# Weight units 21 to 26 each loaded in four transfers of 2 KB a partition, and units 24 to 26 issued behind earlier waits

**Profiler page.** One profiled execution on the slowest core, in us unless ns is written; L12 is line 12 of the kernel. 1 busy time (PEld: TensorE's weight loads), 2 busy tenths in 40 slices (PEclk: granted clock), 3 DMA queues, 4 the chain that ended last, 5 costly groups with the idle time before them and its releaser, 6 DMA issues.

```text
span 349.2 us, 5945 instructions; the slowest of 8 cores (341.9 to 349.2 us)
## 1 busy us (share of the span) xinstructions
PE 233.3 (67%) x2303; PEld 156.3 (45%) x2303; DVE 200.1 (57%) x638; ACT 97.7 (28%) x198; POOL 108.0 (31%) x117
## 2 busy tenths in 40 slices
PE   8999999999999794763333632336433244735984
PEld 6888888998777382430000310002220001613653
DVE  2662456869113085558775568765478765555542
ACT  2666227515302015110411110410112211412224
POOL 5642000650000024432334434335432334353301
PEclk9999999999999988785555675556965555585999
DMA  7999999999993889999999999999999999999910
GB/s 164 311 322 331 267 303 318 332 299 282 335 324 137 218 267 299 332 335 343 340 328 343 343 340 339 319 324 338 328 331 344 328 337 337 317 345 322 342 71 15
DMA packets 17115, 104.34 MB, mean 299 GB/s; under 512 B 2240, under 2 KB 3392, under 8 KB 5824
## 3 DMA queue, kind: packets, MB, share of 16 engines
q0 software_dynamic: 9504, 67.11, 57.3%
q1 hardware_dynamic: 7584, 36.85, 33.8%
HBM read 103.70 MB, written 0.26 MB: 298 GB/s over the span
## 4 chain that ended last, share of the span: by engine, by line
PE 44%; DMA 30%; DVE 17%; ACT 6%; issue 3%; DVEq 0%; POOLq 0%; ACTq 0%
DMA expert_row<-uv,expert 28%; PE bank L574 9%; DVE expert_row L1383 7%; PE bank L539 5%; PE bank L648 4%; PE bank L839 4%; PE bank L834 4%; PE bank L519 3%; DVE hit L1360 2%; PE bank L507 2%; PE bank L508 2%; PE bank L509 2%; ACT gelu L1054 2%; DVE diag L1388 2%; DMA gains_x_t_first_weights<-first 2%
## 5 line engine op out<-in xcount | busy, mean ns | idle before, releaser
L834 PE MATMUL bank<-expert_row,diag 128*32 128x256 f32 x512 | 60.3, 555 | 105.6 <-DVE diag L1388 103.8
L480 POOL DMA_INDIRECT expert_row<-uv,expert x62 | 75.3, 1214 | 165.6 <-PE bank L834 109.4
L1383 DVE SCALAR_TENSOR_TENSOR expert_row<-expert_row,xf 128x1024 f32<-128x1024 f32 x64 | 78.3, 1223 | 36.2 <-DMA expert_row<-uv,expert 35.8
L834 PEld LDWEIGHTS bank<-expert_row,diag 128*32 128x32 f32 x512 | 14.3, 131 | 144.9 <-issue 144.7
L1054 ACT ACTIVATE gelu<-acts,h_rstd 128x1 f32<-128x1 f32 x64 | 18.8, 294 | 155.7 <-DVE expert_row L1383 152.3
L1388 DVE TENSOR_SCALAR diag<-dup,gelu,gate 128x32 f32<-128x32 f32 x64 | 21.9, 342 | 31.0 <-ACT gelu L1054 30.5
L539 PE MATMUL bank<-w_raw,h_gained_t 128*32 128x256 f32 (+1 forms) x512 | 26.5, 353 | 0.5 <-DVE h_gained_t L1274 0.5
L539 PEld LDWEIGHTS bank<-w_raw,h_gained_t 128*32 128x32 f32 x512 | 18.1, 120 | 7.2 <-issue 1.8
L507 PE MATMUL bank<-w_high,xg_t_high 128*128 128x256 f32 x64 | 18.4, 288 | 0.0
L464 POOL TENSOR_SCALAR bias<-valid,bias_far 128x320 f32<-128x320 f32 x4 | 7.1, 1769 | 35.8 <-DMA bias<-bias_near 35.8
L508 PE MATMUL bank<-w_low,xg_t_high 128*128 128x256 f32 x64 | 18.1, 283 | 0.0
(11 more groups left out here) (251 smaller groups left out, 386.3 us busy)
## 6 DMA issues: line engine op xcount, KB each, us to landing
w_raw<-weights SPq DMA_DIRECT2D x25, 1024.0 KB, 14.6
x_t_first_weights<-first SPq DMA_DIRECT2D x7, 640.0 KB, 12.7
x_rows<-x SPq DMA_DIRECT2D x4, 512.0 KB, 19.4
w_ple<-w_ple SPq DMA_DIRECT2D x2, 512.0 KB, 13.4
keys_t<-keys_t SPq DMA_DIRECT2D x1, 1024.0 KB, 17.3
expert_row<-uv,expert POOLq DMA_INDIRECT x62
gains_x_t_first_weights<-first SPq DMA_DIRECT2D x1, 656.0 KB, 6.1
bias<-bias_near SPq DMA_DIRECT2D x1, 384.0 KB, 16.1
```

Source lines behind the costliest of these rows:

```text
L480: nc.gpsimd.indirect_dma_start(row[j % RING][:], None, ins["uv"], bass.IndirectOffsetOnAxis(ap=expert[:, j:j + 1], axis=0)).then_inc(s_row ...
L834: mm(acc[r // 2][quarter[q], 0:UC], diag[j % DIAGS][:], row[j % RING][:, D + q * UC:D + (q + 1) * UC], start=(j % SIDE_PAIRS == 0), stop=( ...
L1383: V_.scalar_tensor_tensor(out=u, in0=u, scalar=1.0, in1=XF[g][:], op0=ALU.mult, op1=ALU.mult, accum_out=acts[:, j:j + 1]).then_inc(s_dot, 1)
```

**Starting point.**

- time, median of 3 runs: 350.32 us (349.15 to 351.44)
- profiled execution, its own time: 350.9 us
- its span (core 1, the slowest): 349.2 us
- spans of cores 0 to 7: 345.0, 349.2, 346.8, 345.9, 341.9, 346.5, 346.7, 341.9 us
- granted clock, cores 0 to 7: 0.775 to 0.785
- busy: PE, DVE, POOL, ACT: 233.3, 200.1, 108.0, 97.7 us
- DMA: 104.34 MB, mean 299 GB/s
- of it software queue (gathers), hardware queue (the rest): 67.11 MB, 36.85 MB

**Reference program.**

```python
h = x
hn = rms_norm(h, norm_mix)
gq, gk, gv, glr, gog, aq, ak, av = jnp.split(hn @ w_in, SPLIT_POINTS, axis=-1)
h = h + jnp.concatenate([gla_group(...), band_attention(...)], axis=-1) @ w_out      # units 12 to 15
# peer_ffn, on rms_norm(h, norm_ffn):
    qh = (xb @ w_q).reshape(PEER_BLOCK, PEER_HEADS, 2, PEER_DK // 2)                 # units 16 to 23
    sc = jnp.einsum('thpd,hpnd->thpn', qh, subkeys)
    # top 16 of both halves, top 16 of their sums: e, gate
    act = jnp.einsum('thkd,td->thk', u_tab[e], xb)
    hid = gate * jax.nn.gelu(act, approximate=False)
    out = jnp.einsum('thk,thkd->td', hid, v_tab[e])
h = h + out
gate = jax.nn.sigmoid(rms_norm(h, norm_ple) @ w_ple_gate)                            # units 24 to 27
h = h + (p @ w_ple) * gate
return rms_norm(h, final_norm)
```

**Modification.** Units 21 to 26 are loaded by four transfers each, of two of the eight blocks of 128 rows, 2 KB a partition, where one transfer of 8 KB a partition stood. The semaphore counts of the places follow. Unit 24 no longer waits for `wo0`; it goes right behind unit 23. Units 25 and 26 wait for `gla_o` (the last reader of the two places that they take) in the place of `wo0`. Unit 27 is as before.

```diff
--- before.py
+++ after.py
@@ -74,6 +74,7 @@
 SPLITS = (U_AV, U_AV + 1)
 RAWS = {0: (U_AV, 20), 1: (1, 12, LAST), 2: (3, 13), 3: (5, 14), 4: (8, 21), 5: (9, 22), 6: (U_GV, 25), 7: (U_AV + 1, 18),
         8: (19,), 9: (U_GV + 1, 26), 10: (23,), 11: (24,), "row1": (16,), "row2": (17,), "row3": (15,)}
+PIECED, PIECES = range(21, LAST), 4
 PLACE = {n: place for place, units in RAWS.items() for n in units}
 
 G_MIX, G_FFN, G_PLE, G_FINAL = 0, ND, 2 * ND, 3 * ND
@@ -336,7 +337,10 @@
         return s_lo, SPLITS.index(n) + 1
 
     def raw_ready(n):
-        return s_raw[PLACE[n]], 16 * (RAWS[PLACE[n]].index(n) + 1)
+        return s_raw[PLACE[n]], raw_begun(n) + 16 * (PIECES if n in PIECED else 1)
+
+    def raw_begun(n):
+        return 16 * sum(PIECES if m in PIECED else 1 for m in RAWS[PLACE[n]][:RAWS[PLACE[n]].index(n)])
 
     tok = [slice(t * P, (t + 1) * P) for t in range(NT)]
 
@@ -359,6 +363,11 @@
         def _(sp):
             def unit(n):
                 sp.dma_start(raw[n][:].rearrange("p k n -> p (k n)"), ins["weights"][n]).then_inc(s_raw[PLACE[n]], 16)
+
+            def unit_in_pieces(n):
+                for k in range(0, ND, ND // PIECES):
+                    sp.dma_start(raw[n][:, k:k + ND // PIECES, :].rearrange("p k n -> p (k n)"),
+                                 ins["weights"][n][:, k * UC:(k + ND // PIECES) * UC]).then_inc(s_raw[PLACE[n]], 16)
 
             sp.dma_start(F0[:], ins["first"][:, 0:4 * ND + FIRST_W]).then_inc(s_first[0], 16)
             for d in range(1, ND):
@@ -402,15 +411,15 @@
                 sp.wait_ge(*ps.was_read(("score", h)))
             sp.dma_start(keys_t[:].rearrange("p u n -> p (u n)"), ins["keys_t"]).then_inc(s_keys, 16)
             sp.wait_ge(*ps.is_full("og0"))
-            unit(21)
+            unit_in_pieces(21)
             sp.wait_ge(*ps.is_full("og1"))
-            unit(22)
+            unit_in_pieces(22)
             sp.wait_ge(*ps.is_full(("ax", ND - 1)))
-            unit(23)
-            sp.wait_ge(*ps.is_full("wo0"))
-            unit(24)
-            unit(25)
-            unit(26)
+            unit_in_pieces(23)
+            unit_in_pieces(24)
+            sp.wait_ge(*ps.is_full("gla_o"))
+            unit_in_pieces(25)
+            unit_in_pieces(26)
             sp.wait_ge(*ps.is_full("wo1"))
             unit(LAST)
             for g in range(SIDES):
```

**Effect.** The edit hardly moved the run time (+0.29%).

| | before | after |
|---|---|---|
| time, median of 20 runs each | 350.36 us (348.4 to 351.4) | 351.03 us (349.8 to 353.0, and one of 360.3) |
| ratio to before, 95% interval | | 1.0029 (1.0015 to 1.0042) |
| profiled execution, its own time | 350.9 us | 350.1 us |
| spans of cores 0 to 7 | see above | 344.1, 346.7, 344.6, 348.4, 342.6, 348.3, 348.2, 343.7 us |
| first `mix_x` to first `x_rows` on TensorE, mean of 8 cores (shortest, longest) | 41.14 us (39.71, 43.52) | 41.55 us (39.71, 44.34) |

The change makes the kernel 0.29% slower, about 1.0 us. The two profiled executions happen to lie the other way round than the medians (350.9 before, 350.1 after), so a difference of a few tenths between single traces is not read as the effect of the change.

The account below looks back on a forecast made before the run. TensorE's chain was taken to bound the kernel up to the first gather (125 us), the DMA in the expert loop. 350.3 us less 2.0 us for the held fetch gave 348.3 us, range 345.5 to 351.2.

Parts of the forecast that it names:

- the 2 us of "issue" in the key scores: Round 0 key scores on core 1: a 2.00 us break, taken for an instruction fetch held up by units 24 to 26.
- the loop wants no earlier weights: Expert loop: the 9 us of transfers that move were not in its way, so moving them gives it little bandwidth.
- the step that failed: Key scores: with engines idle by 119 us and packets a quarter as long, most of core 1's 2.0 us goes.
- the sum: Whole kernel: 350.3 us less 2.0 us for the break in the key scores gives 348.3 us.
- the hole: DMA nearly idle from 108.8 to 115 us; claimed to take up any rate the split loses on 6 MB.
- the strongest way to the other side: Output projection or first queries: fetch collides earlier, short packets move more slowly, gap grows 1 to 2 us: 352 us.

**Why the prediction was wrong.**

**The cause of the loss.** Loading the weight units (1 MB each) in pieces of 2 KB a partition, which made the whole change 0.29% slower (351.03 us against 350.36). With the new waits alone, that is units 24 to 26 issued some 8 to 10 us earlier as single transfers, the kernel took 346.55 us against 347.35 (ratio 0.9988, 0.9970 to 1.0006); with the pieces alone, under the old waits, 349.35 us (ratio 1.0060, 1.0035 to 1.0085). Together they give 1.0029 (1.0015 to 1.0042). Kernels with the new waits and pieces for units 21 to 23 or 24 to 26 only were slower too (1.0037 and 1.0061).

**What the pieces do.** At 94 to 121 us a packet of 8 KB takes 0.309 us in the median and 0.390 in the mean (with the new waits alone), one of 2 KB 0.084 and 0.118 (with the whole change). Four short ones take 0.472 us, 21% more than one long one. From 96 to 107 us the DMA moved 246 GB/s in the mean of eight cores, against 315 both before and with the new waits alone. In one stream of units this adds up: with the new waits, unit 23 ends at 110.3 us in place of 107.6, and unit 26 at 122.7 in place of 118.0.

**Right: what the transfers hold up.** I read the 2 us of "issue" in the key scores as a fetch of instructions held by units 24 to 26. This was shown. With those three loads left out (the gate then computed with other weights), all eight cores ran the stretch from the first x product of the attention to the first rows of x in 39.71 us, without a gap; before, they took 41.14 in the mean and 43.52 at most. TensorE's instruction packet of 16 KB, wanted for the matmul behind the eleventh of the key scores, started at 109.5 to 114.3 us with the loads left out and at 110.2 to 119.8 us before. Before, on the four cores that had the gap it started at 118.4 to 119.8 us, and TensorE went on 1.3 to 1.5 us after it had ended; on the four without it the start was at 110.2 to 116.3 us. The Trainium skill, "Runtime: NRT & Kernel Launch", section "Instruction fetch mechanics", says that the sequencer fetches its program in blocks of 16 KiB, 256 instructions, through a DMA queue of its own, and that the cost is mostly hidden. The trace agrees on the size (18 packets of 16,384 B a core). The cost was hidden on all cores where no bulk was in flight; with bulk in flight up to 2.55 us of it stood open on some.

**Right: the loop wants no earlier weights.** Leaving out 3 MB saved 0.39% (0.21 to 0.57%), about the gap and no more, and putting the same 3 MB behind the first gather made the kernel 2.4% slower (355.07 us against 347.35), some 9.5 us over the kernel without them: 3.1 to 3.2 us for 1 MB, the rate of the loop. So they did not stand in the loop's way where they were, as single transfers. In pieces under the old waits they may have: 128 rows had been gathered 9.4 us after the first gather was issued, where it took 8.0 with the new waits alone.

**Wrong, the step that failed:** "With the engines idle by 119 us and the packets a quarter as long, most of it should go". In the sum, the 2.0 us that this step was to bring came to nothing clear of the noise (0.9988 with the new waits alone), and the split, which the sum put at nothing, cost about 2 us alone (1.0060). The step has three faults.

- The engines were not idle by 119 us. I took 3.1 us for 1 MB, the rate of 8 KB packets, and let the hole take up what the split costs. In fact the transfers ended at 120.5 to 123.7 us.
- The packet in question is wanted well before the matmul that lacks it. It started at 109.5 to 114.3 us when the DMA was free and at 116.8 to 119.2 us after the change. Moving the bulk to 103 to 122 us put it ahead of that packet on all eight cores, where before three cores (3, 4 and 7) had got theirs at 110 to 111 us in the empty hole. On those three the instruction packet before it had started by 106.8 us, on the other five at 107.8 us or later, so the transfers ahead of that earlier packet count too. Ending before 119 us was not the right aim: with the new waits alone the bulk did end at 118.0 us, and the packet still started only at 117.0 in the mean. What the two kernels without any gap had was no bulk from 110 to 121 us.
- The packets' length did not help the fetch. With the new waits the mean stretch was 40.40 us with 8 KB a partition and 41.55 with 2 KB, and the instruction packet in question started at 117.0 and 118.1 us in the mean. The Trainium skill, "DMA: Bandwidth & Descriptors", section "Queues, rings and completion order", says that a DMA engine takes turns between its queues and drains a whole packet, typically 9 to 17 descriptors, before it switches. An estimate from that page, with each transfer of 8 KB in the trace taken for one descriptor of 0.39 us, is 3.5 to 6.6 us for one turn. Before, on the cores with a gap, the instruction packet came 4 to 10 us later than with a free DMA, which is of that order or somewhat more; with 0.118 us for each 2 KB it would be 1.1 to 2.0 us, and of that relief the runs show nothing. The measurement decides.

**Right, but not taken as the likeliest:** the strongest way to the other side was that the fetch collides earlier, in the output projection, while the short packets run more slowly. The short packets did. The earlier collision came in part: up to the end of the output projection the cores lost 0.35 us in the mean after the change (27.92 us against 27.57), and the part with the key scores kept its length (13.63 against 13.57). A gap behind the 49th matmul of the output projection is on no core before; after the change it is on cores 1, 6 and 7 (0.12 to 0.40 us), with the new waits alone on four cores (0.43 to 1.22 us), with pieces for 24 to 26 up to 2.41 us. I took it for 352 us; it was 351.03.

**The size of the gain, too, was overdrawn.** I took the full 2.0 us of core 1. Without any gap the kernel gains 0.39%, 1.4 us. The gap falls on different cores in different executions, and the median of the slowest core does not carry all of the longest one.

**What stays open.** Why 2 KB packets take 21% more a byte is not told apart: in the median it is 9% (0.336 against 0.309 us for 8 KB), the rest are long ones. Nor was the length of the packets tried apart from the number of transfers, as each piece is a transfer of its own, issued one by one. Nor why the pieces of 24 to 26 alone cost as much as all of them: the end of the transfers (120.3 us) does not rank the kernels as the times do, and the start of the second instruction packet does so only roughly. The pieces alone have nearly the stretch of before (41.19 against 41.14 us) in the traces, yet are slower by 0.6%; those two traces come from different sets of runs (before took 350.36 us in one and 347.35 in the other). Against the new waits alone, on the same chip, the stretch is 0.8 us longer and the rows of the first gather come 1.9 us later (132.7 against 130.8 us), which is about the loss, but no run separates the two. Whether 4 KB a partition would do was not tried.

**What to carry to other kernels.**

A gap of "issue" on TensorE in the middle of one row of matmuls, always behind the same one, was here the mark of an instruction fetch; look at when its packet started and what bulk was ahead of it then, not at what is in flight when TensorE stops. Ahead of the gathers the 3 MB cost this kernel 1.4 us, by such a packet, and next to them their full time (9.5 us). Splitting the loads did not make room for others: the same bytes in 2 KB packets stayed in flight longer and cost about 2 us, while moving them brought no gain clear of the noise.

**What the hardware showed that was not expected.**

- The instruction packet that TensorE needs at about 120 us starts at 109.5 to 114.3 us when the DMA is free, and at up to 119.8 us (before) or 120.4 us (new waits, units 24 to 26 in pieces) behind bulk transfers of another queue; most such packets take 0.90 to 1.35 us themselves.
- A packet of 2 KB took 0.084 us in the median (0.118 in the mean), one of 8 KB 0.309 us (0.390). The DMA share read 0.9 or more for both, while from 96 to 107 us the rate was 246 GB/s in the mean of eight cores with the whole change and 315 before: a full share is not a full rate.
